# Loading each weight tile of a decoder step with two transfers of half the columns

## The edit

Every tile is moved in parts of at most 1024 columns, each a transfer of its own, one after the other on the same queue and counted on the same semaphore; `take` waits for the sum of the counts of all parts of the slot so far. A tile of 2048 columns becomes two transfers with rows of 4 KiB, a tile of w_in (1856 columns) becomes 1024 and 832, and the half tiles at the end stay whole.

```diff
-        stream, END = [], {}
+        stream, END, landed = [], {}, [0] * SLOTS
...
-            stream.append((src, dims))
+            parts = -(-int(np.prod(dims)) // (SLOT // 2))
+            landed[len(stream) % SLOTS] += 16 * parts
+            stream.append((src, dims, landed[len(stream) % SLOTS]))
...
-            for n, (src, dims) in enumerate(stream):
+            for n, (src, dims, _) in enumerate(stream):
                 if n == HEAD:
                     sp.wait_ge(page_full[0], 64)
                 if n >= SLOTS:
                     sp.wait_ge(s["tile_used"], n - SLOTS + 1)
-                sp.dma_start(ring[n % SLOTS][:, 0:int(np.prod(dims))], src).then_inc(slot_full[n % SLOTS], 16)
+                c1 = int(np.prod(dims))
+                for c in range(0, c1, SLOT // 2):
+                    cols = slice(c, min(c1, c + SLOT // 2))
+                    sp.dma_start(ring[n % SLOTS][:, cols], src[:, cols]).then_inc(slot_full[n % SLOTS], 16)
...
-                pe.wait_ge(slot_full[n % SLOTS], 16 * (n // SLOTS + 1))
+                pe.wait_ge(slot_full[n % SLOTS], stream[n][2])
```

## The computation

```python
mod = silu(c) @ w_mod + b_mod                       # 2048 x 12288
h   = rms_norm(x, norm1) * (1 + sc1) + sh1
z   = h @ w_in                                      # 2048 x 1856: q latent, kv latent, rotary key, pooling input
attn_o = latent attention (8 heads, low-rank q and kv, causal; the sample group over its cache)
pool_o = pooling mixer (trailing means over 2, 4, 8, 16 positions, a linear map by group)
x = x + g1 * (concat(attn_o, pool_o) @ w_out)       # 2048 x 2048
h = rms_norm(x, norm2) * (1 + sc2) + sh2
y = x + g2 * ((silu(h @ w_gate) * (h @ w_up)) @ w_down)   # 2048 x 5632 twice, 5632 x 2048
```

## The kernel as it stood

| what | value |
|---|---|
| time, median of 3 runs | 864.64 us |
| span of the profiled execution, slowest core (core 3) | 867.9 us |
| spans of the 8 cores in it | 856.7 to 867.9 us |
| PE (matmul) busy | 639.4 us, 74% |
| DVE, ACT, POOL busy | 80.7, 75.4, 26.8 us |
| moved by DMA | 283.90 MB, mean 327 GB/s |
| chain that ended last, by engine | DMA 73%, PE 25%, issue 1% |
| a tile of w_gate, from issue to landing (median) | 25.7 us |

### One profiled run, no edit

One profiled execution on the slowest core, in us unless ns is written; L12 is line 12 of the kernel. 1 busy time (PEld: TensorE's weight loads), 2 busy tenths in 40 slices (PEclk: granted clock), 3 DMA queues, 4 the chain that ended last, 5 costly groups with the idle time before them and its releaser, 6 DMA issues.

```text
span 867.9 us, 6747 instructions; the slowest of 8 cores (856.7 to 867.9 us)
## 1 busy us (share of the span) xinstructions
PE 639.4 (74%) x2971; PEld 211.1 (24%) x2971; DVE 80.7 (9%) x159; ACT 75.4 (9%) x145; POOL 26.8 (3%) x44
## 2 busy tenths in 40 slices
PE   1569998879988796899977666666666666655666
PEld 0124332323353242427213111111111122111111
DVE  0001311221020402100012000000000000000001
ACT  0013221310021210200001000000000000000000
POOL 4600000000010000000000000000000000000000
PEclk9968998999987979567998999999999999999999
DMA  8999899999999999998999999999999999999996
GB/s 263 273 330 312 268 338 338 341 332 335 330 337 330 333 339 338 338 335 303 314 343 342 344 325 340 341 341 338 338 332 348 336 341 335 343 336 330 336 341 228
DMA packets 40843, 283.90 MB, mean 327 GB/s; under 512 B 5179, under 2 KB 5372, under 8 KB 8816
## 3 DMA queue, kind: packets, MB, share of 16 engines
q1 hardware_dynamic: 38544, 276.46, 94.9%
q0 software_dynamic: 1600, 4.67, 1.8%
q10 hardware_dynamic: 672, 2.36, 0.9%
HBM read 282.98 MB, written 0.53 MB: 327 GB/s over the span
## 4 chain that ended last, share of the span: by engine, by line
DMA 73%; PE 25%; issue 1%; POOL 0%; ACT 0%; DVE 0%; SPq 0%; DVEq 0%; POOLq 0%
DMA ring<-in_w_mod 22%; DMA ring<-in_w_down 17%; DMA ring<-in_w_up 15%; DMA ring<-in_w_gate 12%; PE pair L750 4%; PE pair L831 3%; PE pair L1008 3%; PE pair L833 2%; DMA ring<-in_w_out 2%; DMA ring<-in_w_q_b 2%; PE pair L1054 2%; PE pair L792 2%; PE pair L812 1%; PE pair L980 1%; DMA lane<-in_lane 1%; DMA cachetok<-in_cache,idx 1%
## 5 line engine op out<-in xcount | busy, mean ns | idle before, releaser
L1054 PE MATMUL pair<-ring,h2T 128*36 128x512 f32 (+2 forms) x768 | 167.9, 564 | 94.2 <-DMA ring<-in_w_up 55.5
L750 PE MATMUL pair<-ring,cs 128*32 128x512 f32 x768 | 116.2, 712 | 57.2 <-DMA ring<-in_w_mod 47.6
L1008 PE MATMUL pair<-ring,aT 128*36 128x512 f32 (+1 forms) x336 | 81.8, 609 | 47.8 <-DMA ring<-in_w_down 47.7
L1054 PEld LDWEIGHTS pair<-ring,h2T 128*36 128x36 f32 (+1 forms) x768 | 40.3, 114 | 218.7 <-DMA ring<-in_w_up 90.9
L792 PE MATMUL pair<-wk,latT 128*128 128x512 f32 x128 | 64.2, 648 | 0.5 <-ACT krT L352 0.5
L750 PEld LDWEIGHTS pair<-ring,cs 128*32 128x32 f32 x768 | 21.3, 120 | 132.1 <-DMA ring<-in_w_mod 81.0
L1008 PEld LDWEIGHTS pair<-ring,aT 128*36 128x36 f32 (+1 forms) x336 | 16.8, 114 | 111.7 <-DMA ring<-in_w_down 84.8
L509 DVE TENSOR_REDUCE rk<-sqk 128x8 f32<-128x1024 f32 (+1 forms) x19 | 23.1, 1218 | 140.6 <-ACT sqk L358 140.6
L792 PEld LDWEIGHTS pair<-wk,latT 128*128 128x128 f32 x128 | 25.9, 214 | 28.9 <-issue 27.8
L1008 PE MATMUL pair<-ring,mixT 128*36 128x512 f32 (+1 forms) x128 | 28.9, 596 | 3.6 <-DMA ring<-in_w_out 3.6
L831 PE MATMUL pair<-ring,xT 128*51 128x512 f32 (+1 forms) x128 | 30.8, 562 | 0.0
(11 more groups left out here) (238 smaller groups left out, 333.4 us busy)
## 6 DMA issues: line engine op xcount, KB each, us to landing
ring<-in_w_mod SPq DMA_DIRECT2D x96, 1024.0 KB, 24.9
ring<-in_w_gate SPq DMA_DIRECT2D x44, 1024.0 KB, 25.7
ring<-in_w_up SPq DMA_DIRECT2D x44, 1024.0 KB, 26.1
ring<-in_w_down SPq DMA_DIRECT2D x42, 1024.0 KB, 26.4
ring<-in_w_out SPq DMA_DIRECT2D x16, 1024.0 KB, 17.5
ring<-in_w_in SPq DMA_DIRECT2D x16, 928.0 KB, 22.7
ring<-in_w_q_b SPq DMA_DIRECT2D x3, 1024.0 KB, 19.7
xT<-in_xT ACTq DMA_DIRECT2D x2, 1040.0 KB, 20.8
```

Of the source, the lines that this page charges most:

```text
L750: ins = pe.matmul(B[6 + i % 2][32 * j:32 * j + 32, :], cs[:, k, :], w[:, j * BLK:(j + 1) * BLK], start=(k == 0), stop=(k == KD - 1), tile_ ...
L1008: ins = pe.matmul(pair[1][h * HALF_AT:h * HALF_AT + M, a, :], lhsT, w[:, j * BLK:(j + 1) * BLK], start=first, stop=last)
L1054: ins = pe.matmul(out, rows_of(h2T[:, k, :], k == 0), w[:, i, h * w_:(h + 1) * w_], start=(k == 0), stop=(k == KD - 1))
```

## On the chip

Slower: a run takes 3.5% more time than it did.

The changed kernel takes 898.4 us (median of 6 runs, 894.33 to 913.13); the kernel before takes 864.85 us (6 runs, 861.3 to 867.05). The ratio is 1.0353, 95% interval 1.0315 to 1.0391: 3.5% slower, about 30 us. The prediction of 865.5 us, with a range of 857 to 877 us, missed it.

What follows compares the result with a forecast made beforehand. The prediction took the weight stream, limited by memory shared by eight cores, to bound the kernel. With bytes and slots unchanged and extra packets hidden, it added no time for them and forecast 865.5 us, range 857 to 877.

Steps and rivals of the forecast that it cites:

- the weight stream sets the time: Where the change acts, TensorE waits for weight tiles; transfers run at 312 to 348 GB/s, so only their rate moves the end.
- memory shared with other cores is the limit at 338 GB/s: In the weight stream, the memory that eight cores share was taken as the limit, rather than a core's DMA engines.
- the engines can do more than 338: At the very end, with other cores' loads finished, core 3 moves 414 GB/s, so its engines can exceed 338 GB/s.
- the extra packets to be hidden: In the weight stream, about 33,700 rows becoming twice as many and about 4,200 completion packets were given no time.
- if anything, a small loss: Core 7's last four half tiles, rows of 4 KiB: 2 MiB in 6.89 us, 304 GB/s, a drain included; no gain.
- The slower case: In the weight stream, engines pay 263 extra completions at 21 ns: 5.5 us, for 870 us, more if rows cost; slower 0.32.
- The 21 ns: Time for each of roughly 4,370 small weight-queue packets, from about 93 us left after the 8 KiB rows' 388 ns each.
- The chance of 0.32: Chance given to the whole kernel being slower, against 0.48 for within 0.5% and 0.2 for faster.
- The faster case: In the first 43 us, shorter packets let small transfers pass sooner, worth 2 to 5 us; faster 0.2.

## Review

### Why the prediction was wrong

**The main cause.** Rows of 4 KiB instead of 8 double the packets of the weight stream, and each packet more costs about 8 to 9 ns of the time of the engine that moves it, in a stream that is the kernel's limit. With nothing changed but the length of the rows (one transfer for each tile, descriptors cut at 4 KiB) the rate in the middle of the FFN (480 to 740 us) fell from 338 to 328 to 330 GB/s, much as in the changed kernel (331 on core 3), and the kernel took 1.0161 times the time of before (887.83 us beside 873.58, about 14 us). Cut at 2 KiB it ran at 319 GB/s and took 1.0511 times (907.13 us beside 863.03). This is the largest single part of the change's 30 us, about half. The rest comes with the second transfer, much of it before the first product with w_in; its cause is shown only in part.

**What was right.** That the weight stream sets the time: the busy share of the DMA engines is 1.00 in the FFN with and without the change, and the time follows the rate. That memory shared with other cores is the limit at 338 GB/s, rather than a core's engines: near the end of the changed kernel, with rows of 4 KiB, cores 1, 2, 5 and 6 move 396 to 419 GB/s once their neighbours 0, 3, 4 and 7 are through or nearly so. The Trainium skill's page HBM Reference, section Specifications (TRN2), says that the two cores of a pair share a domain's bandwidth, about 425 GB/s for one alone and about 358 for each of two. The trace agrees in kind, with 338 for each of two and 396 to 419 for one whose neighbour is through.

**The step that failed.** From "the engines can do more than 338" the prediction went on to take "the extra packets to be hidden", and gave them no time. That does not follow: the runs show that the packets cost time although the engines could do more. One packet of 8 KiB takes 388 ns at 338 GB/s, two of 4 KiB 397 ns at 330, four of 2 KiB 411 ns at 319. The 33,700 rows that are split make 2,104 packets more for each engine, which at 9.4 ns are 20 us. Measured with the rows alone shortened: 14 us on the slowest core, 16 us on the mean of the eight cores (881.5 beside 865.5 us). The prediction had set this term to zero. Whether the nanoseconds go in the engine or in how the memory answers shorter requests was not settled.

The Trainium skill's page DMA: Bandwidth & Descriptors, section "Why small descriptors are slow (HBM only)", names a fixed overhead of about 3 cycles for each packet and shows it on one of 256 bytes. By that rule, with 32 bytes a cycle, two packets of 4 KiB take 262 cycles where one of 8 KiB takes 259: an estimate of 1.2%. The traces agree in sign and show twice as much, 2.4%.

**The evidence that was given no weight.** The last half tiles of the kernel before, with rows of 4 KiB, came at 304 GB/s against 338. The prediction read this as "if anything, a small loss", with a drain in it, and put nothing into its sum. The sign was that of the outcome; how much of it was the drain was not separated.

**The slower case that was named.** The prediction's own way to slower was that each of the 263 extra completions costs an engine 21 ns, 5.5 us in all, and more if the added rows cost too. Both parts were measured. With long rows kept and a tiny second transfer behind each tile the kernel took 869.29 us beside 863.03, ratio 1.0069: 6 us, 23 ns for each transfer. That the size fits so well is partly luck. The 21 ns were what remains, some 93 us, of about 13,200 us of engine time, and the tiny transfer has an issue and data packets beside its completions, so that it is not shown which of them costs. The chance of 0.32 and the top of the range at 877 us were too low.

**The faster case.** Shorter packets were to let the small transfers of the first 43 us pass sooner, worth 2 to 5 us. They did pass sooner: the tokens (xT) landed 15.6 to 17.7 us after their issue on the eight cores, instead of 18.0 to 20.8, the tables after 15.5 to 17.6 instead of 18.4 to 20.3. But nothing was gained by it, and the start got slower. With the two transfers on the first 64 tiles only the first product with w_in came at 203.3 us instead of 191.0, and the kernel took 875.21 us beside 863.03, ratio 1.0113. Part of that is a dip from 40 to 50 us, to 262 to 281 GB/s on the eight cores, which had 319 to 340 before.

**What stays open.** Short rows (1.6%) and transfers (0.7%) make 2.3% of 3.5%. A part of what is missing lies at the start: halves by columns delay the first product with w_in by 12.3 us, short rows in one transfer by 4.5 and tiny second transfers by 3.9, so about 4 us (0.4%) belong to neither, of which the dip near 45 us is worth about 2. These delays are taken from one trace each and from different chips. The last 0.8% is not accounted for; the intervals of the two parts could cover most of it, and an effect of the two together can't be excluded. That SyncE is held up at its issues (2 to 5 us for two halves, 0.33 us before for a tile) was not the cause, although the chain that ended last passes through these issues for 8 to 11% of the span on cores 0 to 3: with one transfer of 4 KiB rows the issues were as long, with the DMA engines at a busy share of 1.00 to 1.01, and in the changed kernel the engines are as busy as before. A ring of 6 slots instead of 9 costs 1.027 times as well, but by idle engines (share 0.94 between 40 and 180 us) and at 338 GB/s in the FFN, which is another picture.

### What to carry to other kernels

A stream that is at its limit has no free packets, not even when the limit lies behind the engines: before cutting rows, count the packets and price each at the difference of two measured rates, here 8 to 9 ns. A rate that rises when other cores finish says who sets the limit, not that more packets cost nothing. A tile that fits into one transfer is better left whole: halves of its columns cost 3.5% here, halves of its partitions took the kernel from 873.58 to 1201.57 us, and even a tiny second transfer cost up to 23 ns each.

### What was not expected of the hardware

Moving a tile as two transfers of 64 partitions each, rows of 8 KiB kept, took the stream from 338 to about 230 GB/s in the first half of the span with the engines full (1201.57 us beside 873.58). It was not tried which part of that is the choice of partitions. The Trainium skill's page DMA: Bandwidth & Descriptors, section Rules for kernel authors, advises against two transfers to disjoint partition halves because they serialize; this run shows a loss beyond that.

SyncE's issue of a transfer lengthens from 0.33 us to 2 us and more when many packets are queued, and at times also when a tiny transfer follows each tile. With two transfers of 64 partitions, as many transfers, the issues stayed near 0.5 us (median on core 3), though the tiles took 33.6 us to land. This is the timeline of core 3 with a tiny transfer behind each tile:

```profile
603.72 0.34 SPq L301 DMA_DIRECT2D ring<-in_w_up  x1
604.11 2.08 SPq L303 DMA_DIRECT2D extra<-in_w_up  x1
```

So what can be queued seems to be bounded, in a way that neither a count of packets nor one of transfers alone explains here.
